# A mixture-of-experts stream on one core: a ring of four places with one used once, in place of five

## The chip, the core and the metric

One core of a Trainium2 chip runs the whole program in one launch. TensorE (PE) multiplies into PSUM (eight banks of 128 x 512 fp32), VectorE (DVE), ScalarE (ACT) and GpSimd (POOL) work between SBUF and PSUM, and SyncE (SP) issues most of the transfers; all engines follow their own list of instructions and meet through semaphores. The metric is the time of one execution in microseconds (us) on the device, the median of several runs.

## The reference, cut to what matters

256 tokens of width 1024 pass one layer. Its first part (three small mixers: a state space model, a windowed mean and a short convolution, then a projection back to 1024) is the same in both kernels. Its second part is a mixture of 32 experts:

```python
logits = h @ router_w + router_b
top_vals, top_idx = lax.top_k(logits, 4);  gates = softmax(top_vals)
# for every token and each of its 4 experts e:
gu = h @ w_gate_up[e] + b_gate_up[e]                # 1024 -> 2048
gate = minimum(gu[:1024], 7.0);  up = clip(gu[1024:], -7.0, 7.0)
act = gate * sigmoid(1.702 * gate) * (up + 1.0)
y = act @ w_down[e] + b_down[e]                     # 1024 -> 1024
# x = x + sum of the four y, weighted by the gates; out = rmsnorm(x, final_norm)
```

All numbers are fp32. The weights of the experts are 32 x 12.6 MB = 403 MB, read once.

## The kernel before

The experts run in 16 pairs, T = 0 to 15. A pair's weights come as six **units** of 8192 columns in 128 partitions, 4 MB each: four for gate and up (two halves of the depth for each of the two experts), two for down. Units are counted through: pair T has units 6T to 6T + 5; unit 95 is the last. The buffer `ring` holds five units; `slot(n)` is place n mod 5. SP issues the loads one after the other in `stream`: for unit n it waits on `unit_used`, which TensorE raises at the end of each unit, until unit n - 5 is used. The first five units go into memory that the first part of the program also uses, so they wait for marks of that part (`front_used`, `yt_full`, `xo_full`); `FRONT_UNITS` is what TensorE adds to `unit_used` there. The last unit comes in four pieces (`PIECES`), each with its own semaphore.

TensorE's order in a pair is written out by hand in `experts`: bias products for gate and up (L1482); the first expert's 64 products of 64 rows by 512 columns (`gate_up`, L1450, units 0 and 1 of the pair); two transposes (L1493); the second expert's first half (unit 2); the turn of the first expert's activations (`turn_act`, L1461); the second half (unit 3); bias products for down (L1506); the first expert's down (`down`, L1467, unit 4) with the second turn in its middle; the gather of the next pair's tokens (L1437) or, in the last pair, two products that spread the final norm's row over the partitions (L1517); the second expert's down (unit 5); and four scatter products (L1537) that spread the weighted results over the 256 tokens. DVE and ACT work on the activations beside it: ACT copies the results of down for half the columns (`y_out`, L729), DVE the other half (L1100), and DVE adds the scatter products to the sums in `acc` (L1121).

Fifteen pairs run in a hardware loop of three turns of five pairs (`LOOPS`, `TURN`) on each of SP, PE, DVE and ACT; pair 15 stands behind the loop. Behind it the final norm: ACT squares each quarter of `acc` with a running sum (L757) and takes roots (L762), DVE adds a bias (L1155) and makes reciprocals, POOL and DVE multiply by the norm row (L567, L1158), ACT and DVE by the reciprocal (L767, L1176), and SP and ACT store the four quarters. A second round for experts with over 64 tokens stands behind a branch; with this input it is not taken.

Of the kernel before, what the change touches and what calls it, by code (L numbers as in the profile page):

```python
# [28 lines left out]
P = 128  # L29
# [20 lines left out]
RING = 5  # L50
# [3 lines left out]
FRONT_UNITS = 5  # L54
PAIR_UNITS = 6
TURN = 5
LOOPS = 3
LAST = TURN * LOOPS
ROUND_UNITS = 100
PIECES = ((0, 3), (3, 6), (6, 7), (7, 8))  # L60
# [11 lines left out]
SC_BANK = (6, 7, 0, 1)  # L72

# [7 lines left out]
class Signals:  # L81


    def __init__(self, sem):
# [17 lines left out]
        self.last_piece = [sem(f"last_piece{i}") for i in range(3)]  # L102
# [14 lines left out]
        self.hc_ready = sem("hc_ready")  # L117
# [99 lines left out]
        self.sqrt_loaded = sem("sqrt_loaded")  # L217
# [4 lines left out]
        self.fin_m0 = sem("fin_m0")  # L222
# [13 lines left out]
def build_program(nc, x_tok, x_t, consts, cols, ssm, w_in, w_glu, w_out, b_gu, w_gu, w_dn, b_dn, out):  # L236
    ctx = ExitStack()
    with ctx:  # L238
# [6 lines left out]
        ring = sb("ring", RING * UNIT)  # L245
# [63 lines left out]
        def sq_half(n):  # L309
            return at(ring, UNIT + 512 * n, 512)  # L310
# [61 lines left out]
        landed = [sem(f"landed{i}") for i in range(RING)]  # L372
# [17 lines left out]

        def slot(n):
            return at(ring, (n % RING) * UNIT, UNIT)

# [8 lines left out]
        def base_units(r, t):  # L402

            return r * ROUND_UNITS + t * (TURN * PAIR_UNITS)

# [18 lines left out]
        def _(sync):  # L424
# [14 lines left out]
            def stream(r, t, p, last=False):  # L439


                for u in range(PAIR_UNITS):
                    n = PAIR_UNITS * p + u
                    sync.wait_ge(s.unit_used, base_units(r, t) + n + 1)
                    if p == 0:
                        if u == 0:
                            sync.wait_ge(s.front_used, 3)
                        elif u == 1:
                            sync.wait_ge(s.yt_full, 2)
                        elif u == 2:  # L450
                            sync.wait_ge(s.xo_full, 8)
                        elif u == 3:
                            sync.wait_ge(s.front_used, 6)
                        elif u == 4:
                            sync.wait_ge(s.front_used, 7)
                    if u < 4:
                        src = w_gu[bass.ds(t * (4 * TURN) + (4 * p + u), 1), :, :]
                    else:
                        src = w_dn[bass.ds(t * (2 * TURN) + (2 * p + u - 4), 1), :, :]
                    src = src.rearrange("e p f -> p (e f)")  # L460
                    if last and u == 5:
                        for i, (k0, k1) in enumerate(PIECES):
                            sync.dma_start(slot(n)[:, D * k0:D * k1], src[:, D * k0:D * k1]).then_inc(
                                s.last_piece[i] if i < 3 else landed[n % RING], 16)
                    else:
                        sync.dma_start(slot(n), src).then_inc(landed[n % RING], 16)

            def all_pairs(r):
                with sync.Fori(0, LOOPS) as t:
                    for p in range(TURN):  # L470
                        stream(r, t, p)
                stream(r, LOOPS, 0, True)

            all_pairs(0)
            sync.wait_ge(s.flag_ready, 1)
            more = sync.value_load(flag[0:1, 0:1], min_val=0, max_val=1)
            with sync.If(more > 0):
                with sync.Fori(1, ROUNDS) as r:
                    for n in range(PAIRS * PAIR_UNITS, ROUND_UNITS):
                        sync.wait_ge(s.unit_used, r * ROUND_UNITS + (n + 1 - ROUND_UNITS))  # L480
                        sync.dma_start(slot(n), w_dn[0, :, :]).then_inc(landed[n % RING], 16)
                    all_pairs(r)
            for sig, n, i, h in ((s.fin_act, 1, 0, 0), (s.fin_dve, 1, 1, 0), (s.fin_dve, 2, 0, 1)):
# [7 lines left out]
        def _(pool):  # L491
# [79 lines left out]
        def _(act):  # L571
# [142 lines left out]
            def experts(r, t, p, last=False):  # L714
# [12 lines left out]
                def y_out(i):  # L727
                    act.wait_ge(s.unit_used, FRONT_UNITS + base_units(r, t) + PAIR_UNITS * p + 5 + i)
                    A(ysb[64 * i:64 * i + 64, 0:512], ps[0:64, Y_BANK[i], :], ACT.Copy).then_inc(s.y_free, 1)  # L729
# [4 lines left out]
                if last:  # L734
                    act.wait_ge(s.fn_full, r + 1)
                    A(gsb, ps[:, 4, :], ACT.Copy)
                    A(tsb, ps[:, 5, :], ACT.Copy).then_inc(s.fn_ready, 1)
# [10 lines left out]
            more = act.value_load(flag[0:1, 0:1], min_val=0, max_val=1)  # L748
# [3 lines left out]
            A(ff_sd, epsc, ACT.Sqrt).then_inc(s.sqrt_loaded, 1)  # L752
            act.wait_ge(s.sqrt_loaded, 1)
# [896 lines left out]
```

## Time and profile before

| | us |
|---|---|
| three runs | 1052.59 (median), 1052.13, 1052.67 |
| the profiled execution | 1052.21 |
| its span, first to last instruction | 1050.0 |
| TensorE busy | 980.4 (93%) |
| TensorE idle ahead of products of gate and up, for a load of weights | 19.4 |
| the same ahead of products of down | 13.4 |
| bytes moved | 421.8 MB, 402 GB/s in the mean |

The page cuts the span into 40 slices of 26.25 us and gives for each the share of busy time in tenths, and the bytes that the DMA engines moved in GB/s. A timeline lists groups of one line's instructions with their start and length; in brackets stands the idle time ahead of them and what ended it. Times are us from the start of the span. A matmul of fp32 with 512 columns shows as two records, so "x64" are 32 products. A load's "landing" is the time from its issue to the last of its sixteen counts.

### The profile page before, as it was taken

To read this page: it belongs to the slowest core of one execution; us is meant where nothing else is said; L and a number is where in the kernel's file an instruction comes from. 1 tells how busy PE (TensorE), PEld (TensorE's weight loads), DVE (VectorE), ACT (ScalarE), POOL (GpSimd) and SP (SyncE) were. 2 spreads that over 40 slices of the span, in tenths; PEclk is the share of its full clock that TensorE was granted. 3 is DMA by queue.
4 is the path that set the end of the run, shared out by engine and by line. 5 is a ranking of instruction groups with operands and counts; after the bars stand their busy time and mean duration, and the time that the engine had idled before them with its cause. 6 is when DMAs were issued, how large, how long until landed. Compare 5 with 4: busy or idle time off the path is not lost. (4 is left out here: it accounts for less than half of the span.)

```text
span 1050.0 us, 12954 instructions
## 1 busy us (share of the span) xinstructions
PE 980.4 (93%) x5476; PEld 405.5 (39%) x5476; DVE 276.0 (26%) x591; ACT 121.3 (12%) x213; POOL 49.7 (5%) x38
## 2 busy tenths in 40 slices
PE   8999999999999998999979999889989999989996
PEld 6876534343434332432424333323424332423322
DVE  6874413131212221212222122212222131221122
ACT  3334300000000000101000000001000000000003
POOL 1960000000000000000000000000000000000000
PEclk9999999999999998999999999989999999999999
DMA  9549789999999999999999999999999999999992
GB/s 358 197 167 423 316 338 424 434 433 426 436 428 433 433 425 433 431 430 429 433 431 430 429 435 433 428 429 434 428 434 428 434 433 425 436 428 431 433 405 80
DMA packets 21113, 421.79 MB, mean 402 GB/s; under 512 B 2432, under 2 KB 2560, under 8 KB 8512
## 3 DMA queue, kind: packets, MB, share of 16 engines
q1 hardware_dynamic: 19472, 417.59, 93.1%
q10 hardware_dynamic: 1280, 1.77, 0.5%
q0 software_dynamic: 304, 1.57, 0.4%
q8 instruction: 48, 0.79, 0.3%
q14 instruction: 9, 0.07, 0.0%
HBM read 418.70 MB, written 1.05 MB: 400 GB/s over the span
## 5 line engine op out<-in xcount | busy, mean ns | idle before, releaser
L1450 PE MATMUL ps<-ring,arena 128*64 128x512 f32 x2048 | 456.9, 602 | 19.5 <-DMA ring<-w_gu 19.4
L1450 PEld LDWEIGHTS ps<-ring,arena 128*64 128x64 f32 x2048 | 144.3, 138 | 310.9 <-issue 287.3
L1467 PE MATMUL ps<-ring,arena 128*64 128x512 f32 x1024 | 230.3, 597 | 13.5 <-DMA ring<-w_dn 13.4
L1103 DVE TENSOR_SCALAR arena<-ps 128x512 f32<-128x512 f32 x32 | 22.1, 691 | 459.9 <-PE ps L1450 459.9
L1467 PEld LDWEIGHTS ps<-ring,arena 128*64 128x64 f32 x1024 | 70.7, 137 | 149.7 <-issue 142.9
L1100 DVE COPY arena<-ps 64x512 f32<-64x512 f32 x32 | 22.2, 694 | 197.0 <-PE ps L1467 197.0
L1537 PE MATMUL ps<-arena 128*128 128x512 f32 x128 | 59.1, 605 | 13.9 <-DVE arena L1100 13.9
L1437 PEld LDWEIGHTS ps<-arena,xn 128*128 128x128 f32 x512 | 58.4, 192 | 13.4 <-issue 13.4
L1437 PE MATMUL ps<-arena,xn 128*128 128x128 f32 x512 | 61.4, 278 | 0.9 <-DVE arena L1131 0.9
L1121 DVE TENSOR_TENSOR acc<-ps,acc 128x512 f32<-128x512 f32 x64 | 44.3, 692 | 28.5 <-PE ps L1537 28.5
L567 POOL TENSOR_TENSOR xn<-acc,arena 128x512 f32<-128x512 f32 x2 | 2.5, 1274 | 944.7 <-DVE acc L1121 944.7
L717 ACT ACTIVATE arena<-ps 128x256 f32<-128x256 f32 x16 | 6.1, 383 | 324.7 <-PE ps L1493 324.7
L1537 PEld LDWEIGHTS ps<-arena 128*128 128x128 f32 x128 | 23.0, 189 | 50.9 <-issue 49.2
L729 ACT ACTIVATE arena<-ps 64x512 f32<-64x512 f32 x32 | 18.9, 590 | 203.3 <-PE ps L1467 203.3
L725 ACT ACTIVATE arena<-ps 128x512 f32<-128x512 f32 x32 | 19.1, 597 | 188.6 <-PE ps L1461 188.6
L721 ACT ACTIVATE arena<-arena 128x512 f32<-128x512 f32 x32 | 20.1, 630 | 130.9 <-DVE arena L1103 130.9
L1092 DVE TENSOR_TENSOR arena<-ps,arena 128x512 f32<-128x512 f32 x32 | 22.1, 691 | 36.7 <-PE ps L1437 36.7
L1220 PE MATMUL ps<-ring 128*128 128x512 f32 x64 | 28.6, 596 | 0.2 <-ACT ring L656 0.2
L1232 PE MATMUL ps<-ring 128*128 128x256 f32 x128 | 28.4, 380 | 0.0
L1482 PE MATMUL ps<-arena 32*64 32x512 f32 x256 | 19.6, 671 | 7.6 <-issue 7.6
L1232 PEld LDWEIGHTS ps<-ring 128*128 128x128 f32 x128 | 24.1, 190 | 3.8 <-issue 0.7
L1461 PEld LDWEIGHTS ps<-arena 128*128 128x128 f32 x128 | 13.4, 140 | 26.0 <-issue 26.0
(255 smaller groups left out, 468.2 us busy)
## 6 DMA issues: line engine op xcount, KB each, us to landing
ring<-w_gu SPq DMA_DIRECT2D x64, 4096.0 KB, 39.3
ring<-w_dn SPq DMA_DIRECT2D x31, 4096.0 KB, 36.4
ring<-w_in SPq DMA_DIRECT2D x5, 1024.0 KB, 16.3
ring<-w_out SPq DMA_DIRECT2D x4, 1024.0 KB, 17.0
ring<-w_dn SPq DMA_DIRECT2D x2, 1536.0 KB, 32.2
ring<-w_in SPq DMA_DIRECT2D x2, 512.0 KB, 5.3
ring<-w_glu SPq DMA_DIRECT2D x1, 1024.0 KB, 17.7
xn<-x_tok POOLq DMA_DIRECT2D x1, 1024.0 KB, 5.4
```

The source lines that it names most:

```text
L721: A(tsb, gsb, ACT.Tanh, scale=ALPHA / 2).then_inc(s.th_ready, 1)
L1092: TT(xtg[:, 4 * b:4 * b + 4, :], r3(ps[:, b, :], 4), nf, ALU.mult).then_inc(s.xtg_ready, 1)
L1100: v.tensor_copy(ysb[64 * i:64 * i + 64, 512:1024], ps[64:P, Y_BANK[i], :]).then_inc(s.y_free, 1)
L1103: TS(gsb, ps[:, 2 + 2 * i, :], LIMIT, None, ALU.min).then_inc(s.g_ready, 1)
L1121: TT(o, ps[:, SC_BANK[n], :], o, ALU.add).then_inc(s.sc_added, 1)
L1220: return mm(ps[:, 2 + n, :], raw[:, k % 4, (n // 2) * P:(n // 2 + 1) * P], r3(wts(unit), 2)[:, k % 2, (n % 2) * 512:(n % 2) * 512 + 512], ...
L1232: last = mm(ps[:, 2 + f // 2, (f % 2) * TOK:(f % 2 + 1) * TOK], r3(wts(2 + k // 2), 2)[:, k % 2, f * P:(f + 1) * P], xg[:, k, :], start=(k ...
L1437: last = mm(ps[:, b, (k % 4) * P:(k % 4 + 1) * P], r3(xn[:, :], NT)[:, i, k * P:(k + 1) * P], sel[:, i].rearrange("p e c -> p (e c)"), sta ...
L1450: last = mm(ps[64 * h:64 * h + 64, 2 + 2 * e + b, :], xtg[:, k, 64 * e:64 * e + 64], r3(slot(n), 4)[:, k % 4, FE * b + 512 * h:FE * b + 51 ...
L1467: last = mm(ps[64 * h:64 * h + 64, Y_BANK[e], :], act_t[e][:, (kf % 4) * P + (kf // 4) * 64:(kf % 4) * P + (kf // 4) * 64 + 64], r3(slot(n ...
L1482: mm(ps[64 * h:64 * h + 64, 2 + g, :], onehot[32 * g:32 * g + 32, h, :], bias[32 * g:32 * g + 32, :], start=True, stop=False, skip_group_c ...
L1537: mm(ps[:, SC_BANK[n], :], scat_t[:, i * P:(i + 1) * P], ysb[:, 512 * h:512 * h + 512], start=True, stop=True).then_inc(s.sc_full, 1)
```

## The change

- **The ring.** `RING` is four. A fifth place (`EXTRA`, same total size) takes unit 4 once; later it holds the final norm's row `fnb` and what ACT's squares write. `place` gives units 5, 6, 7 ... the places 0, 1, 2, 3, 0 ...; `credit` is the count of used units for which a load waits: units 5 to 8 wait for units 0 to 3, unit n from 9 on for unit n - 4.
- **Early units in pieces.** Unit 5 comes in quarters and unit 6 in halves, each issued when the same part of unit 0 or 1 is used (`first_used`).
- **The loop.** Pair 0 stands ahead of the loop and pair 15 behind; the loop has seven turns of two pairs.
- **The last pair.** Units 93, 94 and 95 come in four, three and five pieces (`last_arrived`). The norm row's products move ahead of unit 92, ACT's copy of it ahead of its first tanh. The biases of down move ahead of unit 93 (into other banks, `Y_LAST`), and behind them TensorE adds the old sums: `old_sum` multiplies a quarter of `acc` by the identity into a bank of `SUM_BANK`, three there and the fourth in the middle of unit 94. The scatter products then add to these banks.
- **The end.** DVE's four adds and POOL's two products are gone; ACT squares straight from PSUM, DVE multiplies by reciprocal and norm row in one pass for three quarters; the fourth goes by DVE and ACT. The root's table is loaded in the last pair.

The diff, cut to its core:

```diff
-RING = 5
+RING = 4
...
-FRONT_UNITS = 5
+FRONT_UNITS = 4
...
-TURN = 5
-LOOPS = 3
-LAST = TURN * LOOPS
...
-PIECES = ((0, 3), (3, 6), (6, 7), (7, 8))
+TURN = 2
+LOOPS = 7
+EXTRA = 4
...
+PIECES = {3: ((0, 1), (1, 2), (2, 3), (3, 4)), 4: ((0, 4), (4, 6), (6, 8)), 5: ((0, 2), (2, 4), (4, 6), (6, 7), (7, 8))}
...
+Y_LAST = (2, 3)
+SUM_BANK = (0, 1, 7, 5)
...
+        def place(n):
+            return n if n <= 4 else (n - 1) % RING
         def slot(n):
-            return at(ring, (n % RING) * UNIT, UNIT)
+            return at(ring, place(n) * UNIT, UNIT)
...
+        def credit(r, t, n):
+            return base_units(r, t) + (n + 1 if n < 4 else n if n < 9 else FRONT_UNITS + n - 3)
...
-            def stream(r, t, p, last=False):
-                for u in range(PAIR_UNITS):
-                    n = PAIR_UNITS * p + u
-                    sync.wait_ge(s.unit_used, base_units(r, t) + n + 1)
...
+            def stream(r, t, n):
+                sync.wait_ge(s.unit_used, credit(r, t, n))
+                sync.dma_start(slot(n), source(t, n)).then_inc(landed[place(n)], 16)
+            def early_units(r):
+                for i in range(4):
+                    if i < 3:
+                        sync.wait_ge(s.first_used, 4 * r + (i + 1))
...
+                        sync.wait_ge(s.unit_used, credit(r, 0, 5))
+                    o = slice(HALF * i, HALF * i + HALF)
+                    sync.dma_start(slot(5)[:, o], source(0, 5)[:, o]).then_inc(landed[place(5)], 16)
+                for i in range(2):
+                    if i < 1:
+                        sync.wait_ge(s.first_used, 4 * r + 4)
                     else:
...
+                        sync.wait_ge(s.unit_used, credit(r, 0, 6))
+                    o = slice(2 * HALF * i, 2 * HALF * (i + 1))
+                    sync.dma_start(slot(6)[:, o], source(0, 6)[:, o]).then_inc(landed[place(6)], 16)
...
+            def all_units(r):
+                early_units(r)
+                for n in range(7, 9):
+                    stream(r, 0, n)
                 with sync.Fori(0, LOOPS) as t:
-                    for p in range(TURN):
-                        stream(r, t, p)
-                stream(r, LOOPS, 0, True)
-            all_pairs(0)
+                    for n in range(9, 9 + TURN * PAIR_UNITS):
+                        stream(r, t, n)
+                for u in range(3, PAIR_UNITS):
+                    n = PAIR_UNITS + u
+                    sync.wait_ge(s.unit_used, credit(r, LOOPS, n))
+                    for i, (k0, k1) in enumerate(PIECES[u]):
+                        o = slice(UNIT // (4 if u == 3 else 8) * k0, UNIT // (4 if u == 3 else 8) * k1)
+                        sync.dma_start(slot(n)[:, o], source(LOOPS, n)[:, o]).then_inc(
+                            last_piece(u, i) or landed[place(n)], 16)
...
+            sync.wait_ge(s.front_used, 7)
+            stream(0, 0, EXTRA)
+            all_units(0)
...
-            pool.wait_ge(s.fn_ready, 1)
-            more = pool.value_load(flag[0:1, 0:1], min_val=0, max_val=1)
-            pool.wait_ge(s.fn_ready, more * (ROUNDS - 1) + 1)
-            for h in range(2):
-                pool.wait_ge(s.sc_added, more * (4 * PAIRS * (ROUNDS - 1)) + (4 * PAIRS - 2 + h))
-                tt(at(xn, 512 * h, 512), at(acc, 512 * h, 512), (gsb, tsb)[h], ALU.mult).then_inc(s.fin_m0, 1)
...
+                if last:
+                    act.wait_ge(s.fn_full, r + 1)
+                    A(fnb, ps[:, 0:2, :], ACT.Copy).then_inc(s.fn_ready, 1)
...
+                    A(ff_sd, epsc, ACT.Sqrt)
...
-            for n in range(4):
-                act.wait_ge(s.sc_added, more * (4 * PAIRS * (ROUNDS - 1)) + (4 * PAIRS - 2 + n))
-                A(sq_half(n), at(acc, 512 * n, 512), ACT.Square, accum_out=ff_ss[:, n:n + 1]).then_inc(s.fin_sq, 1)
...
+            def fin_square(n):
+                act.wait_ge(s.sc_full, more * (4 * PAIRS * (ROUNDS - 1)) + (4 * PAIRS - 3 + n))
+                A(sq_half(n), ps[:, SUM_BANK[n], :], ACT.Square, accum_out=ff_ss[:, n:n + 1]).then_inc(s.fin_sq, 1)
...
+            fin_square(0)
+            fin_square(1)
+            fin_sqrt(0)
+            fin_square(2)
+            fin_square(3)
+            fin_sqrt(1)
...
-                for n in range(4):
+                for n in () if last else range(4):
...
+            def fin_out(n):
+                STT(out=at(xn, 512 * n, 512), in0=ps[:, SUM_BANK[n], :], scalar=ff_r[:, n // 2:n // 2 + 1],
+                    in1=fnb[:, 512 * (n % 2):512 * (n % 2) + 512], op0=ALU.mult, op1=ALU.mult).then_inc(s.fin_dve, 1)
...
             fin_bias(0)
+            fin_root(0)
+            fin_out(0)
             fin_bias(1)
...
+            fin_out(1)
+            TT(at(xn, 1024, 512), ps[:, SUM_BANK[2], :], fnb[:, 0:512], ALU.mult).then_inc(s.fin_m1, 1)
             fin_root(1)
...
+            fin_out(3)
...
-            def gate_up(r, t, p, e, k):
+            def gate_up(r, t, p, e, k, last_pair=False):
...
-                if k % 4 == 0:
+                if last_pair and e == 1 and k >= 4:
+                    last_arrived(r, 3, k - 4)
+                elif k % 4 == 0:
                     arrived(r, t, n)
...
+                elif p == 0 and e == 0 and k in (0, 1, 2, 5):
...
+                if last_pair:
+                    for h in range(2):
+                        last = mm(ps[:, h, :], sel16[32 * h:32 * h + 32, :], bdn[32 * h:32 * h + 32, :],
+                                  start=True, stop=True)
+                    last.then_inc(s.fn_full, 1)
...
+                def old_sum(n):
+                    mm(ps[:, SUM_BANK[n], :], ident, at(acc, 512 * n, 512), start=True, stop=False, skip_group_check=True)
+                if last_pair:
+                    down_bias()
+                    pe.wait_ge(s.fn_ready, r + 1)
+                    for n in range(3):
+                        old_sum(n)
...
+                    gate_up(r, t, p, 1, k, last_pair)
+                if not last_pair:
+                    down_bias()
...
                     if kf == 4:
+                        if last_pair:
+                            pe.wait_ge(s.gu_free, 2 * T + 4)
+                            old_sum(3)
                         turn_act(T, 1)
...
+                    if last_pair:
+                        last_arrived(r, 4, kf)
+                    elif kf == 0:
+                        arrived(r, t, PAIR_UNITS * p + 4)
+                    down(p, 0, kf, last_pair)
+                if not last_pair:
                     gather(r, t, p + 1)
...
+                    if last_pair:
+                        last_arrived(r, 5, kf)
+                    down(p, 1, kf, last_pair)
...
-                    mm(ps[:, SC_BANK[n], :], scat_t[:, i * P:(i + 1) * P], ysb[:, 512 * h:512 * h + 512],
-                       start=True, stop=True).then_inc(s.sc_full, 1)
+                    mm(ps[:, (SUM_BANK if last_pair else SC_BANK)[n], :], scat_t[:, i * P:(i + 1) * P],
+                       ysb[:, 512 * h:512 * h + 512], start=not last_pair, stop=True,
+                       skip_group_check=True).then_inc(s.sc_full, 1)
...
+                experts(r, 0, 0)
                 with pe.Fori(0, LOOPS) as t:
-                    for p in range(TURN):
+                    for p in range(1, 1 + TURN):
                         experts(r, t, p)
-                experts(r, LOOPS, 0, True)
+                experts(r, LOOPS, 1, True)
```

The order on SP at the first units. Before, one load stands for every unit (w_gu of gate and up, w_dn of down); the rows are those of units 4 to 6:

```order
L466 DMA ring<-w_dn 128x8192
L444 REGISTER_ALU
L466 ISA [waits unit_used]
L466 DMA ring<-w_dn 128x8192
L444 REGISTER_ALU
L466 ISA [waits unit_used]
L466 DMA ring<-w_gu 128x8192
```

Now, the rows of units 3 to 8 and the loop's start behind them:

```order
L467 DMA ring<-w_gu 128x8192 [waits unit_used,front_used]
L467 DMA ring<-w_dn 128x8192 [waits unit_used,front_used]
L478 DMA ring<-w_dn 128x2048 [waits first_used] x3
L478 DMA ring<-w_dn 128x2048 [waits unit_used]
L485 DMA ring<-w_gu 128x4096 [waits first_used]
L485 DMA ring<-w_gu 128x4096 [waits unit_used]
L467 DMA ring<-w_gu 128x8192 [waits unit_used] x2
L491 UNCONDITIONAL_BRANCH
```

Units 5 and 6 are cut, and the loop begins with unit 9.

The order on TensorE in the last pair, from the second half of its second expert's gate and up (unit 93) through unit 94. Before:

```order
L1450 MATMUL ps<-ring,arena 64x512 [waits landed3]
L1450 MATMUL ps<-ring,arena 64x512 x15
L1502 REGISTER_ALU
L1506 MATMUL ps<-arena 64x512 [waits gu_free]
L1506 MATMUL ps<-arena 64x512 x3
L1509 REGISTER_ALU
L1467 MATMUL ps<-ring,arena 64x512 [waits landed4,t_free]
L1467 MATMUL ps<-ring,arena 64x512 x7
L1461 MATMUL ps<-arena 128x128 [waits t_free,act_ready]
L1461 MATMUL ps<-arena 128x128 x3
L1467 MATMUL ps<-ring,arena 64x512 x8
L1517 MATMUL ps<-arena 128x512 x2
```

Now, from the transposes ahead of unit 92 to the first products of unit 93 (L1510 is gate and up, L1559 the norm row, L1571 the biases of down, L1577 the old sums):

```order
L1555 MATMUL ps<-arena 128x128
L1559 MATMUL ps<-arena 128x512 x2
L1510 MATMUL ps<-ring,arena 64x512 [waits landed3]
L1510 MATMUL ps<-ring,arena 64x512 x15
L1523 MATMUL ps<-arena 128x128 [waits t_free,act_ready]
L1523 MATMUL ps<-arena 128x128 x3
L1571 MATMUL ps<-arena 64x512 [waits gu_free]
L1571 MATMUL ps<-arena 64x512 x3
L1577 MATMUL ps<-acc,arena 128x512 [waits fn_ready]
L1577 MATMUL ps<-acc,arena 128x512 x2
L1510 MATMUL ps<-ring,arena 64x512 [waits loaded2]
L1510 MATMUL ps<-ring,arena 64x512 x3
```

Norm row, biases and three old sums now stand ahead of unit 93.

## Rows read from the trace of the kernel before

**Rows 1.** The page, slices: GB/s moved by the DMA engines.

```profile
GB/s 358 197 167 423 316 338 424 434 433 426 436 428 433 433 425 433 431 430 429 433 431 430 429 435 433 428 429 434 428 434 428 434 433 425 436 428 431 433 405 80
```

**Rows 2.** Timeline of PE, pair 0: start, length, engine, line, operation, [idle before].

```profile
128.81 13.95 PE L1450 MATMUL ps<-ring,arena 128*64 128x512 f32 x64
...
143.06 7.09 PE L1450 MATMUL ps<-ring,arena 128*64 128x512 f32 x32
...
166.46 3.84 PE L1437 MATMUL ps<-arena,xn 128*128 128x128 f32 x32
170.22 7.09 PE L1467 MATMUL ps<-ring,arena 128*64 128x512 f32 x32
...
182.85 13.95 PE L1450 MATMUL ps<-ring,arena 128*64 128x512 f32 x64
```

**Rows 3.** Timeline of PE, units 50 and 56.

```profile
589.84 7.09 PE L1450 MATMUL ps<-ring,arena 128*64 128x512 f32 x32 [0.29 <-DMA ring<-w_gu]
...
648.13 2.37 PE L1450 MATMUL ps<-ring,arena 128*64 128x512 f32 x10 [0.30 <-DMA ring<-w_gu]
```

**Rows 4.** Busy time by stretch; the last three are PE's clock, DMA share, GB/s.

```profile
126.00:137.00 11.00, 11.00 (x71) 4.66 (x71) 1.38 (x2) 0.00 (x0) 0.00 (x0) 1.00 0.01 3
```

**Rows 5.** Line 466 in four stretches: units 4, 5, 10 and 11, issue and landing.

```profile
DMA to landing us min/median/max: 14.8/14.8/14.8
...
DMA to landing us min/median/max: 13.7/13.7/13.7
...
L466 SPq DMA_DIRECT2D ring<-w_dn x1: 333/333/333, 177.5 to 177.5; - x1
...
DMA to landing us min/median/max: 20.7/20.7/20.7
...
L466 SPq DMA_DIRECT2D ring<-w_dn x1: 333/333/333, 190.2 to 190.2; - x1
```

**Rows 6.** Timeline of PE, the last pair from unit 92 on.

```profile
1001.08 7.09 PE L1450 MATMUL ps<-ring,arena 128*64 128x512 f32 x32 [0.44 <-DMA ring<-w_gu]
...
1010.66 8.78 PE L1450 MATMUL ps<-ring,arena 128*64 128x512 f32 x32 [1.91 <-DMA ring<-w_gu]
...
1028.24 1.13 PE L1517 MATMUL ps<-arena 32*128 32x512 f32 x4
1029.30 7.09 PE L1467 MATMUL ps<-ring,arena 128*64 128x512 f32 x32
1037.19 3.70 PE L1537 MATMUL ps<-arena 128*128 128x512 f32 x8 [0.80 <-DVE arena L1100]
```

**Rows 7.** Line 463, the four pieces of unit 95: issues (ns, first and last), landing.

```profile
L463 SPq DMA_DIRECT2D ring<-w_dn x4: 328/428/432, 993.4 to 994.8; - x4
...
DMA to landing us min/median/max: 30.6/34.2/35.4
```

**Rows 8.** Line 485, three stores of the output: issues (ns, first and last), landing.

```profile
L485 SPq DMA_DIRECT2D out<-xn x3: 347/397/451, 1045.5 to 1046.3; - x3
...
DMA to landing us min/median/max: 2.1/2.5/3.3
```

**Rows 9.** Line 1541, TensorE's branch at the loop's end: ns min, median, max.

```profile
L1541 PEldq COMPARE_BRANCH  x3: 83/7012/7052, 394.5 to 981.8; - x3
```

**Rows 10.** Timeline of PE, first units of pairs 4 and 5, a jump between.

```profile
344.99 13.95 PE L1450 MATMUL ps<-ring,arena 128*64 128x512 f32 x64
...
403.80 15.50 PE L1450 MATMUL ps<-ring,arena 128*64 128x512 f32 x64
```

**Rows 11.** Groups by line behind the last expert: busy us, mean ns of one.

```profile
L757 ACT ACTIVATE ring<-acc 128x512 f32<-128x512 f32 x4 | 2.5, 622 | 0.1
...
L1158 DVE TENSOR_TENSOR xn<-acc,ps 128x512 f32<-128x512 f32 x2 | 1.3, 677 | 0.0
...
L762 ACT ACTIVATE arena<-arena 128x1 f32<-128x1 f32 x2 | 0.6, 295 | 2.1 <-DVE arena L1155 2.1
```

**Rows 12.** Busy time by stretch, in unit 93: PE's clock is the third last.

```profile
1012.00:1014.00 2.00, 2.00 (x8) 0.73 (x6) 0.00 (x0) 0.00 (x0) 0.00 (x0) 0.50 0.90 385
```

More of the change, by code:

```diff
@@ L101, in __init__ @@
         self.unit_used = sem("unit_used")
-        self.last_piece = [sem(f"last_piece{i}") for i in range(3)]
+        self.first_used = sem("first_used")
         self.sq_x = sem("sq_x")
@@ L371, in build_program @@
         s = Signals(sem)
-        landed = [sem(f"landed{i}") for i in range(RING)]
+        landed = [sem(f"landed{i}") for i in range(RING + 1)]
         loaded = [sem(f"loaded{i}") for i in range(FRONT_LOADS)]
@@ L478, in _ @@
                 with sync.Fori(1, ROUNDS) as r:
[L479 to L483, printed above, removed]
+                    sync.wait_ge(s.unit_used, r * ROUND_UNITS)
+                    sync.dma_start(at(ring, 3 * UNIT, UNIT), w_dn[0, :, :]).then_inc(landed[3], 16)
+                    for n in range(EXTRA):
+                        stream(r, 0, n)
+                    sync.wait_ge(s.fn_ready, r)
+                    stream(r, 0, EXTRA)
+                    all_units(r)
+            for sig, n, i, h in ((s.fin_dve, 1, 0, 0), (s.fin_dve, 2, 0, 1), (s.fin_dve, 3, 1, 1)):
                 sync.wait_ge(sig, n)
@@ L1138, in _ @@
             gathered(0, 0, 0)
+            more = dve.value_load(flag[0:1, 0:1], min_val=0, max_val=1)
             all_pairs(0)
-            more = dve.value_load(flag[0:1, 0:1], min_val=0, max_val=1)
             with dve.If(more > 0):
                 with dve.Fori(1, ROUNDS) as r:
+                    for n in range(4):
+                        dve.wait_ge(s.sc_full, r * (4 * PAIRS) + (n - 3))
+                        v.tensor_copy(at(acc, 512 * n, 512), ps[:, SUM_BANK[n], :]).then_inc(s.sc_added, 1)
                     dve.wait_ge(s.scat_ready, r * PAIRS)
@@ L1427, in arrived, with last_arrived @@
             def arrived(r, t, n):
-                pe.wait_ge(landed[n % RING], (r * (ROUND_UNITS // RING) + t * PAIR_UNITS + n // RING + 1) * 16)
+                m = n if n < 4 else n - 1
+                if n == EXTRA:
+                    pe.wait_ge(landed[EXTRA], r * 16 + 16)
+                else:
+                    cut = {0: 48, 1: 16}.get(place(n), 0) if n > 4 else 0
+                    pe.wait_ge(landed[place(n)], r * (RING_TURNS * 16 + {0: 48, 1: 16}.get(place(n), 0))
+                               + t * (PAIR_UNITS // 2 * 16) + ((m // RING + 1) * 16 + cut))
+            def last_arrived(r, u, k):
+                for i, (k0, k1) in enumerate(PIECES[u]):
+                    if k == k0 and last_piece(u, i):
+                        pe.wait_ge(last_piece(u, i), r * 16 + 32)
+                    elif k == k0:
+                        arrived(r, LOOPS, PAIR_UNITS + u)
             def gather(r, t, p):
@@ L1551, in _ @@
                 with pe.Fori(1, ROUNDS) as r:
-                    for n in range(PAIRS * PAIR_UNITS, ROUND_UNITS):
-                        pe.wait_ge(landed[n % RING], r * (16 * ROUND_UNITS // RING))
-                        mm(ps[:, 3, 0:128], slot(n)[:, 0:128], slot(n)[:, 0:128], start=True,
-                           stop=True).then_inc(s.unit_used, 1)
+                    pe.wait_ge(landed[3], r * (16 * RING_TURNS))
+                    idle = at(ring, 3 * UNIT, P)
+                    mm(ps[:, 4, 0:P], idle, idle, start=True, stop=True).then_inc(s.unit_used, 1)
                     pe.wait_ge(s.sc_added, r * (4 * PAIRS) + 1)
```

148 lines of the change are left out of this document (61 added, 87 removed).

## The prediction

> **What bounds the kernel now.** I read the slices of the page first [rows 1]: from the seventh slice on 424 to 436 GB/s are moved, with 405 in the last but one, and TensorE is busy 93% of the span, so two resources are near their end and the pace of each decides. TensorE's own pace is that of the first pairs [rows 2]: pair 0 starts its first unit at 128.81 us, pair 1 at 182.85, so 54.04 us for six units, with no wait for weights. The stream's pace shows where TensorE waits for it [rows 3]: at 589.84 and, one pair later at the same unit, at 648.13; 58.29 us a pair, 9.715 us for each 4 MB. The stream is slower by 4.25 us a pair. TensorE starts behind it, works that off, and from the middle of the kernel on the end of the stream sets the end.
>
> Then, where did the stream stop? Between 126 and 137 us it moved 3 GB/s [rows 4]: all five slots held weights not yet used, and unit 5 waited for unit 0. It was issued at 136, alone, and landed 13.7 us later [rows 5]: 9.7, and 4.0 for a start from rest. From then on the queue never ran dry; unit 10 landed at 177.5 + 20.7 = 198.2 [rows 5].
>
> Last, the end [rows 6]: TensorE waits for units 92 (0.44 us) and 93 (1.91), and then no more: units 94 and 95 keep it busy until 1029.30 + 7.09 = 1036.39, while the last piece of 95 landed at 994.8 + 35.4 = 1030.2 [rows 7], six us earlier. From the first scatter product at 1037.19 to the end of the span at 1050.0 it is 12.8 us.
>
> **The change, part by part.**
>
> *Early pieces: the stream restarts earlier.* The first quarter of unit 5 goes out when the first quarter of unit 0 is used, at 128.81 + 1.9 = 130.7 in place of 135.9, where unit 0 ends. Units 5 to 8 then land some 5 us earlier than now, unit 8 near 130.7 + 4.0 + 4 x 9.715 = 173.6. TensorE doesn't come to unit 5 before 170.22, so this alone moves nothing.
>
> *Ring of four: the stream stops again.* Unit 4's place is not used again. Units 5 to 8 follow units 0 to 3, as before; from unit 9 on each load waits for the unit four before it, not five. Unit 9 waits for unit 5, which ends at 170.22 + 7.09 = 177.31 [rows 2]: the load that goes out at 177.5 now [rows 5] waits for the same. Nothing is queued then (unit 8 landed at 173.6), so it lands at 177.5 + 13.7 = 191.2. Unit 10 waits for unit 6, the release of the load at 190.2 [rows 5], one us before 191.2, and lands at 203.9. Unit 11, released near 196.8, is queued 7 us ahead and needs no restart. What the early pieces gained is gone at unit 9, and the stream stands 203.9 - 198.2 = **5.7 us later** than before. Bounds: with 2.1 us for a restart (the shortest landing of an output, taken as latency alone [rows 8]) instead of 4.0, 3.8 us; with 14.8 for 13.7 (unit 4, whose queue also had nearly run dry, and which shared the engines with small loads [rows 5]), 6.8. I take 5.7, since unit 5, a 4 MB load from rest, is the nearest row.
>
> *Loop of two pairs: six jumps back in place of two.* A jump holds TensorE's sequencer 7.0 us [rows 9]. Of this TensorE loses 6.3: the first units of pairs 4 and 5 lie 403.80 - 344.99 = 58.81 apart, not 54.04, and the two units there take 15.50 instead of 13.95 [rows 10]. The cover is the slack of 4.25 a pair, 8.5 a turn of two pairs: TensorE still meets the stream in each turn, and what it loses costs nothing. If it lost more than 8.5, the rest would be on the path. The tightest place is the first jump: unit 18 ends at 128.81 + 3 x 54.04 + 7.09 + 6.3 = 304.3, so unit 22, which takes its slot, may move from 308.3 (4.0 later), and the stream is busy until 203.9 + 11 x 9.715 = 310.8: it holds by 2.5 us. SP, DVE and ACT make their jumps while they wait for TensorE; that costs nothing as long as they are shorter than those waits.
>
> *Last pair: longer by what is put in.* TensorE's chain starts at unit 88, the last for which it waits in pair 14, and reaches unit 92 with 0.44 us to spare [rows 6]. All of that moves by 5.7. In front of unit 92 now stand the two products of the final norm (1.06 us, from 1028.24 to 1029.30): start at 1001.08 - 0.44 + 5.7 + 1.06 = 1007.4, after the landing (1006.7). From here TensorE waits no more. In pair 0, without waits, unit 2 to the end of unit 5 is 143.06 to 177.31, 34.25 us [rows 2]; the gather goes (166.46 to 170.22, 3.76), the four old sums come (shaped like the four scatter products, 3.70 with the run-out [rows 6]; 3.5 taken): 34.0. The last expert ends at 1041.4 in place of 1036.39: **+5.0**. The pieces of units 93 to 95 gain nothing: TensorE reaches unit 93 some 11 us after 1007.4, when it has landed (1016.4), and the last rows at 1040.5, when the stream ended at 1035.9. ACT's copy of the norm row, and the tanh that it delays by a us, are covered by unit 92's 7.09; its table load by unit 95. If that cover were gone, the copy would cost about 1.2.
>
> *Behind the last expert: shorter by 3.2.* Now each product is added on DVE, then squared on ACT, and POOL, DVE and ACT scale. Then: the fourth sum is there 3.7 us after the first product begins [rows 6], its square takes 0.62, the root 0.30 [rows 11]; DVE has by then written the first block and the third product and goes on with the last half. Square to 4.3, root to 4.8 with a read of the sum, reciprocal and hand-overs to 5.9 (DVE is busy until 5.7 with three passes of about 0.7 [rows 11]), last half 0.75: 6.7. Two outputs leave together; with 2.5 to land (now 2.1 to 3.3, the last issued at 1046.3 [rows 8]) and the 0.4 that lie between the last landing and the end, it is 9.6 against 12.8. Bounds: 8.8 (landing 2.1, hand-overs free) to 10.5 (landing 3.3).
>
> **Sum.** Span 1050.0 + 5.0 - 3.2 = 1051.8. The profiled execution took 1052.21, 2.2 more than its span; the median of the runs is 1052.59, 0.4 above it: 1051.8 + 2.2 + 0.4 = **1054.4** us, +0.17%. A measurement of this kernel can tell about 0.2% (2.1 us, here 1054.7) from no change. With the bounds of the restarts (-1.9, +1.1) and of the tail (-0.8, +0.9) the forecast's own range is 1051.7 to 1056.4.
>
> **Rules weighed.** The four pieces of the last unit landed from 993.4 + 30.6 to 994.8 + 35.4: 6.2 us for the last 2.5 of 4 MB, the stream's pace [rows 7]; pieces in a queue cost nothing here. The Trainium skill ("SBUF — State Buffer", section "The DMA setup-cost knee") speaks against cutting: about 2 us fixed for every transfer, so few large ones; its figure would put, as an estimate, 12 us on the six extra pieces at the end. By that rule the change is slower; the rows don't agree with it for queued pieces.
>
> The branch row shows 7.0 us for the jump over five pairs and 83 ns for the one not taken [rows 9]. The Trainium skill ("Runtime: NRT & Kernel Launch", section "Instruction fetch mechanics") says that a taken branch stalls for a fetch if its target lies outside the window held. By that rule a shorter body may jump for less; no row here shows one. It makes rival 2 less likely.
>
> **Rivals.**
> 1. *The clock falls in the last chain* (slower). After the 1.91 us ahead of unit 93 the granted clock fell to 0.50, 1.2 GHz [rows 12], and the unit took 8.78 instead of 7.09 [rows 6]. The waits ahead of units 50 and 92 [rows 3, 6] ended without a fall. Where a later landing follows, it hides the loss; at unit 88's wait or behind it nothing would: 1054.4 + 1.7 = 1056.1. That place decides.
> 2. *A jump loses more than 8.8 us* (slower). Unit 22 then starts late, and TensorE alone comes to pair 15 later than the stream allows, which is 1001.08 - 0.44 - 14.25 (two units, as in [rows 2]) + 5.7 = 992.1: at 10 us a jump 128.81 + 15 x 54.04 + 60 = 999.4, so 7.3 us, 1061.7. Against it: the jump shown lost 6.3.
> 3. *Pieces pay a fixed price* (slower): six extra ones at 2.1 us [rows 8] end the stream at 1035.9 + 12.6 = 1048.5, TensorE 0.9 behind it, 8.0 later than forecast: 1062.4. Against it: the 6.2 us above.
> 4. *Restarts cost 2.1 us* (no difference): 1.9 less, 1052.5.
> 5. *The stream doesn't stop at unit 9 and the early gain stays* (the pieces do what they can; faster): the chain moves by -5 in place of +5.7, 1043.7. Against it: unit 5 ends 4 us after unit 8 has landed.
>
> **How the numbers follow.** Forecast 0.66, of which a third, 0.22, lies above 1054.7 (from there to 1056.4 is that share of its own range); rivals 1 to 5: 0.10, 0.07, 0.03, 0.11, 0.03. Slower by over 0.2%: 0.22 + 0.10 + 0.07 + 0.03 = 0.42. Within: 0.44 + 0.11 = 0.55. Faster: 0.03. The range takes in the forecast's own, rivals 1 and 4, and a little of both together: 1051.4 to 1057.2; rivals 2, 3 and 5 are left out.
>
> **What would show it.** Right: no data moves for 5 to 7 us before about 179 and for some 2 us near 190; units 9 and 10 land 13.7 after issue; TensorE waits neither for unit 92 nor for any piece; the last expert ends near 1041, 5 us behind the stream; from the first scatter product to the end 9.6. Wrong: loads are queued at 175 us, or TensorE waits for a piece in the last pair, or pair 14 doesn't wait for weights at all (then the jumps set the end), or the clock is at 0.50 in the last pair.

## The result, and the profile after

The kernel after the change takes **1048.69 us** (median of 13 runs, 1047.9 to 1051.1) against 1052.57 before (13 runs, 1052.07 to 1054.66): ratio 0.9967, 95% interval 0.9959 to 0.9975. It is faster by 0.33%; the forecast was 1054.4, slower by 0.17%, and the time lies below the range of 1051.4 to 1057.2. The profiled execution took 1050.09 us, with a span of 1048.3; its first unit landed 2.1 us later than in the execution shown of before.

The page of after, its span and the slices of GB/s, which answer to [rows 1]:

```profile
span 1048.3 us, 12955 instructions
GB/s 346 210 129 435 344 359 322 380 438 422 437 433 429 436 425 438 429 431 435 426 438 426 435 434 428 438 424 438 429 433 435 426 438 429 431 434 428 438 414 178
```

Four slices in a row, the fifth to the eighth (105 to 210 us), are below 400 where before has two (105 to 157 us): the stream stops again there, as forecast. Line 467 of after, issue and landing of units 9, 10 and 92 ([rows 5] have units 10 and 11 of before):

```profile
L467 SPq DMA_DIRECT2D ring<-w_gu x1: 348/348/348, 179.9 to 179.9; - x1
...
DMA to landing us min/median/max: 12.7/12.7/12.7
...
L467 SPq DMA_DIRECT2D ring<-w_dn x1: 342/342/342, 192.4 to 192.4; - x1
...
DMA to landing us min/median/max: 13.3/13.3/13.3
...
L467 SPq DMA_DIRECT2D ring<-w_gu x1: 333/333/333, 972.1 to 972.1; - x1
...
DMA to landing us min/median/max: 30.7/30.7/30.7
```

Unit 9 lands 12.7 after its issue and unit 10 13.3, where a unit in a running stream needs 9.7 behind the one before it. Busy time by stretch (columns as in [rows 4]): the DMA engines move nothing for the first microsecond shown and are busy for half of the next four, while TensorE works through most of it.

```profile
177.00:178.00 1.00, 1.00 (x8) 0.37 (x6) 0.00 (x0) 0.00 (x0) 0.00 (x0) 1.00 0.00 0
178.00:182.00 4.00, 3.20 (x12) 1.09 (x9) 1.05 (x2) 0.59 (x1) 0.00 (x0) 1.00 0.49 131
```

The last pair on PE answers to [rows 6]:

```profile
1002.47 1.13 PE L1559 MATMUL ps<-arena 32*128 32x512 f32 x4
1003.53 7.09 PE L1510 MATMUL ps<-ring,arena 128*64 128x512 f32 x32
...
1014.92 7.09 PE L1510 MATMUL ps<-ring,arena 128*64 128x512 f32 x32
1021.84 3.60 PE L1529 MATMUL ps<-ring,arena 128*64 128x512 f32 x16
...
1026.86 10.52 PE L1529 MATMUL ps<-ring,arena 128*64 128x512 f32 x48
1038.18 3.70 PE L1614 MATMUL ps<-arena 128*128 128x512 f32 x8 [0.80 <-DVE arena L1143]
```

No product of the last pair waits for a weight; from 1003.53 to 1026.86 + 10.52 = 1037.38 it is 33.85 us. The table has each stretch of the two profiled executions, as forecast and as found. A landing is issue plus time to landing of that unit's load: unit 0 at 86.58 and 88.69, unit 10 at 198.18 and 205.78, unit 92 at 1001.03 and 1002.77 us.

| stretch | before, us | after, us | change | forecast |
|---|---|---|---|---|
| span start to landing of unit 0 | 86.58 | 88.69 | +2.1 | 0 |
| unit 0 to unit 10 (early pieces, ring) | 111.60 | 117.09 | +5.5 | +5.7 |
| **unit 10 to unit 92 (82 units of stream)** | **802.85** | **796.99** | **-5.9** | **0** |
| landing of unit 92 to its first product | 0.05 | 0.76 | +0.7 | +0.7 |
| that to the end of the last expert | 35.31 | 33.85 | -1.5 | -1.3 |
| from there to the end of the span | 13.61 | 10.92 | -2.7 | -3.2 |
| span | 1050.0 | 1048.3 | -1.7 | +1.8 |

Every stretch that the prediction priced came within 0.5 us. The first, which the change doesn't touch, differs between executions: unit 0 landed between 86.2 and 88.8 in all those of this text. Without it the span is 3.8 us shorter, about what the medians say (3.9). The third was held for unchanged and gave 5.9 us. In 82 units, 797.0 is 9.72 each, the pace that [rows 3] gave; it is *before* that was slower than its own pace. Line 466 of before, units 25 and 26:

```profile
L466 SPq DMA_DIRECT2D ring<-w_gu x1: 332/332/332, 312.5 to 312.5; - x1
...
DMA to landing us min/median/max: 31.4/31.4/31.4
...
L466 SPq DMA_DIRECT2D ring<-w_gu x1: 333/333/333, 320.1 to 320.1; - x1
...
DMA to landing us min/median/max: 35.0/35.0/35.0
```

They landed at 343.9 and 355.1, 11.2 apart and not 9.7, with both long in the queue. Four of the 82 landings were so, 1.5 us each; after has none of that size (one is 0.45 us too long). What differs in the queues are two lines of the DMA section, the instruction packets between 130 and 1000 us (packets, MB, share of 16 engines), before and after:

```profile
q8 instruction: 35, 0.57, 0.3%
q14 instruction: 3, 0.02, 0.0%
```

```profile
q8 instruction: 7, 0.11, 0.1%
q14 instruction: 2, 0.02, 0.0%
```

And TensorE's branch at the loop's end, which took 7012 ns at its median [rows 9]:

```profile
L1620 PEldq COMPARE_BRANCH  x7: 76/208/232, 288.7 to 983.7; - x7
```

Instructions come as packets through the same 16 DMA engines as the weights, and q8 goes with TensorE's code, 10,968 of the 12,955 instructions of after: whole executions have 20, 24, 28 and 45 packets of q8 where 4, 6, 8 and 16 pairs stand written out (after and, below, e4, e5, e1). The theory (**instructions**): a loop of five pairs was fetched anew in each turn, one of two pairs is fetched once and stays, and the stream pays for the fetching. The rivals: the **jumps** (their 7 us and the clock behind them), the **early pieces**, and the **last pair**.

### The profile page after: what moved, and what is told of

Its sections match the earlier page's. It is cut to its first block, busy times and chain, and to the rows that moved or that the text cites. A ratio compares the mean times of both kernels' runs of the same rounds, so it can differ in the third digit from the quotient of the medians.

```text
span 1048.3 us, 12955 instructions
## 1 busy us (share of the span) xinstructions
PE 985.5 (94%) x5484; PEld 408.9 (39%) x5484; DVE 273.7 (26%) x587; ACT 120.8 (12%) x211; POOL 47.2 (4%) x36
## 4 chain that ended last, share of the span: by engine, by line
PE 64%; DMA 30%; DVE 4%; ACT 1%; issue 1%; SPq 0%; DVEq 0%; ACTq 0%
PE ps L1529 22%; PE ps L1510 22%; DMA ring<-w_gu 17%; DMA ring<-w_dn 13%; PE ps L1495 6%; PE ps L1614 3%; PE ps L1276 2%; PE ps L1264 2%; PE ps L1523 1%; PE ps L1571 1%; PE ps L1544 1%; DMA xn<-x_t 1%; DVE arena L1143 1%; PE ps L1409 1%; PE ps L1301 0%
## 5 line engine op out<-in xcount | busy, mean ns | idle before, releaser
L1510 PE MATMUL ps<-ring,arena 128*64 128x512 f32 x2048 | 460.2, 605 | 25.8 <-DMA ring<-w_gu 25.7
L1510 PEld LDWEIGHTS ps<-ring,arena 128*64 128x64 f32 x2048 | 145.2, 139 | 319.6 <-issue 287.0
L1164 DVE TENSOR_TENSOR acc<-ps,acc 128x512 f32<-128x512 f32 x60 | 41.5, 692 | 26.8 <-PE ps L1614 26.8
L1149 DVE SCALAR_TENSOR_TENSOR arena<-arena 128x512 f32<-128x512 f32 x32 | 22.2, 692 | 4.8 <-ACT arena L754 1.7
L1151 DVE SCALAR_TENSOR_TENSOR arena<-arena 128x512 f32<-128x512 f32 x32 | 22.1, 692 | 1.1
## 6 DMA issues: line engine op xcount, KB each, us to landing
ring<-w_dn SPq DMA_DIRECT2D x9, 1024.0 KB, 22.8
```

The lines of the kernel that those rows point to most:

```text
L1149: STT(out=tsb, in0=tsb, scalar=1.0, in1=gsb, op0=ALU.add, op1=ALU.mult).then_inc(s.h_ready, 1)
L1164: TT(o, ps[:, SC_BANK[n], :], o, ALU.add).then_inc(s.sc_added, 1)
L1510: last = mm(ps[64 * h:64 * h + 64, 2 + 2 * e + b, :], xtg[:, k, 64 * e:64 * e + 64], r3(slot(n), 4)[:, k % 4, FE * b + 512 * h:FE * b + 51 ...
```

## The experiments

The runs of before taken beside these had medians of 1052.2 to 1052.4 us. "Stream" is the time from the landing of unit 10 to that of unit 92 in the profiled execution, "packets" the instruction packets (q8 + q14) from 130 to 1000 us. A ratio is to the runs of before taken beside the run.

| run | us (median) | ratio to before, 95% | stream | packets |
|---|---|---|---|---|
| before | 1052.57 | | 802.9 | 35 + 3 |
| after | 1048.69 | 0.9959 to 0.9975 | 797.0 | 7 + 2 |
| e1 loop written out | 1052.96 | 0.9999 to 1.0017 | 801.1 | 32 + 5 |
| e2 before + early pieces | 1049.80 | 0.9964 to 0.9985 | 803.3 | 35 + 4 |
| e3 no early pieces | 1048.62 | 0.9948 to 0.9975 | 797.5 | 7 + 2 |
| e6 loop of four pairs | 1054.24 | 1.0007 to 1.0025 | 803.0 | 36 + 4 |
| e4 five places, then four | 1040.41 | 0.9868 to 0.9899 | 800.3 | 11 + 2 |
| e5 five places longer | 1041.70 | 0.9881 to 0.9912 | 798.6 | 15 + 3 |
| e7 e4, no early pieces | 1043.52 | 0.9907 to 0.9934 | 798.2 | 11 + 2 |
| e8 last units whole | 1050.11 | 0.9970 to 0.9988 | 796.9 | 7 + 2 |
| e9 GpSimd, written out, longer | 1121.87 | 1.0650 to 1.0679 | 827.9 | 6 + 50 |
| e10 GpSimd, in a loop, longer | 1122.95 | 1.0650 to 1.0679 | 797.1 | 7 + 3 |
| e11 GpSimd, written out | 1071.55 | 1.0168 to 1.0196 | 819.9 | 6 + 38 |
| e12 GpSimd, in a loop | 1048.78 | 0.9955 to 0.9979 | 796.8 | 7 + 3 |

### No jump at all, and a body of four pairs

```diff
-TURN = 2
-LOOPS = 7
+TURN = 14    # e1;  e6: TURN = 4, LOOPS = 3, three pairs ahead of the loop
+LOOPS = 1
```

> The changed kernel with its loop of two pairs written out: fourteen pairs in a row, no jump on any engine, the same ring, pieces, last pair and end. Theory (instructions): in the kernel before, TensorE's instructions of the five-pair loop were fetched through the DMA engines all the time (35 instruction packets between 130 and 1000 us against 7 after the change), and that cost the weight stream four landings 1.5 us too long, 5.4 us in all; the two-pair body stays where it is, and that is the gain. Written out, every instruction is fetched again though nothing jumps: some 35 packets in that stretch, landings that are 1 to 1.5 us long again, and 1048.7 + 5 = 1053.5 us (1051.5 to 1055). Rival (jumps): what counted were the three jumps of 7.0 us and the clock that fell behind them; with no jump at all the time is that of the changed kernel, 1048.7, or up to 1 us less.

> The changed kernel with a loop of four pairs that turns three times, and three pairs ahead of it, in place of a loop of two that turns seven times; ring, pieces, last pair and end as in the change. TensorE's body is then some 2240 instructions long (1120 in the change, 2800 before). Theory (instructions; a body that fits is kept, one that doesn't is fetched again every turn): if 2240 are too many, 25 to 35 instruction packets fall between 130 and 1000 us, the loop's jump takes microseconds again and the time is 1051 to 1054; if they fit, it is 1048.7 with some 10 packets, of the three pairs ahead of the loop and the first turn. Rival (jumps, by their number): two turns back in place of six, 1048.7 or less whatever is fetched.

Without a jump the gain is gone: 1052.96 us, 4.3 above the change, with 32 packets of q8 and three landings 1.5 us too long. The rival of the jumps falls. With four pairs 36 packets of q8 came and the time was 1054.24 us, just above the 1051 to 1054 expected; the branch was slow again, and four landings were 1.2 to 1.7 us too long, three more 0.3:

```profile
L1620 PEldq COMPARE_BRANCH  x3: 76/5943/7794, 516.9 to 987.8; - x3
```

So a body of two pairs is kept and one of four isn't. On the branch bears a rule of the Trainium skill ("Runtime: NRT & Kernel Launch", section "Instruction fetch mechanics"): a taken branch stalls for a fetch if its target lies outside the window held. The traces agree with it if that window holds two pairs and not four: 208 ns against 5.9 us. The same section of the Trainium skill calls the cost of going on in straight code "mostly hidden" and full unrolling what kernels prefer. It is hidden from TensorE here (pairs 0, 1 and 2 of e1 start 54.0 us apart, as in after), but the stream pays, and the measurement decides: written out, this kernel is 4.3 us slower.

### The early pieces, with the ring of four and of five

e3 loads units 5 and 6 whole in the changed kernel; e2 adds the pieces to the kernel before, in each of its loop's three turns:

```diff
+elif n in (5, 6):
+    parts = {5: 4, 6: 2}[n]
+    for i in range(parts):
+        if i < parts - 1:
+            sync.wait_ge(s.first_used, (r * (LOOPS + 1) + t) * 4 + (i + 1 if n == 5 else 4))
+        else:
+            sync.wait_ge(s.unit_used, base_units(r, t) + n + 1)
+        o = slice(UNIT // parts * i, UNIT // parts * (i + 1))
+        sync.dma_start(slot(n)[:, o], src[:, o]).then_inc(landed[n % RING], 16)
```

> The changed kernel with units 5 and 6 loaded whole, all else as it is. Theory: the ring of four stops the stream between units 6 and 10 however early it starts, because unit 9 has to wait for the fourth unit before it; so the early start is given back and the time is 1048.7 +- 0.5 us. Rival (the early pieces are the gain): 1048.7 + 4.5 = 1053 us.

> The kernel before, ring of five places, with one part of the change alone: units 5 and 6 of every turn are loaded in four and two pieces as the quarters and halves of the place come free. If pieces are free and the ring of five doesn't stop (as the prediction's rival 5 has it), unit 5 is issued some 9 us sooner and lands some 4 to 5 us sooner, unit 6 and all later units likewise, and the whole stream and the end come 4 to 5 us sooner: 1052.6 - 4.5 = 1048.1 us (1047 to 1049.5). Rival (each piece pays a price of its own at its landing, some 2 us): little or nothing is gained, 1051.5 to 1054, the more so since loop turns 2 and 3 cut their units 5 and 6 too.

In the change they give nothing: 1048.62 us. With five places they give 2.6 us against the 1052.38 of before beside e2, less than the 4.5 expected. Unit 10 came 107.7 us after unit 0 in place of 111.6, 0.4 was lost on the way to unit 92, and unit 0 itself landed 1.0 us later in this profiled execution, so unit 92 came 2.4 us sooner. Neither run explains the result; both say that the ring of four, by stopping at units 9 and 10, throws away what the pieces bring.

### Five places first, four later

So a ring that keeps five places until TensorE has caught up should keep the early start and still free the fifth place. e4, cut to its core:

```diff
+FIRST = 3
+FIVE = 17
 def place(n):
-    return n if n <= 4 else (n - 1) % RING
+    return n % 5 if n < FIVE else place(n - 5 if n < FIVE + RING else n - RING)
...
-experts(r, 0, 0)
+for p in range(FIRST):
+    experts(r, 0, p)
```

e5 has FIRST = 5, FIVE = 29; e7 is e4 with units 5 and 6 whole.

> The changed kernel, but the ring keeps five places up to unit 16 and four from then on (the place of unit 16 is the one used no more), with three pairs ahead of a loop of two pairs that turns six times; early pieces, last pair and end as in the change. Theory: the stop at units 9 and 10 is what the ring of four costs and the only reason why the early pieces gain nothing; by unit 17 TensorE has made up its late start and waits for the weights, so that the fourth unit before is used in time and nothing stops. Unit 10 landed 107.7 us after unit 0 with five places and early pieces, 117.1 with the change: 9.4 us sooner, some 1 us given back for the instructions of two more pairs written out. 1048.7 - 8.5 = 1040.2 us (1039 to 1042), faster than both kernels. Rival (the stop only moves to unit 17, where the ring gets smaller): 1046 to 1049.

> As the run with five places up to unit 16, but five up to unit 28, with five pairs ahead of a loop of two that turns five times. Theory: if five places up to unit 16 are already enough for the stream not to stop, twelve units more gain nothing, and 1120 more instructions of TensorE are written out and fetched once, some 10 packets and one more landing that is 1.5 us long: 0.5 to 1.5 us above the run with five up to unit 16, some 1041.2 us. Rival (the stop moves to where the ring gets smaller, and gets shorter there the later it is): 1 to 3 us below that run.

> As the run with five places up to unit 16, but units 5 and 6 are loaded whole. Theory: where the ring doesn't stop the stream, the early pieces keep what they gain; unit 10 landed 111.6 us after unit 0 in the kernel before, 107.7 with early pieces, so this run is 3 to 4.5 us above the one with pieces, some 1044 us. Rival (early pieces gain nothing in any ring that gets to four places): the same time as with pieces.

All three came within 0.5 us of what was expected. **e4 at 1040.41 us beats both kernels**: 12.0 us below before (ratio 0.9884) and 8.3 below the change. Busy time of e4 in two stretches, the same in which the change's stream stopped, and its start of unit 92:

```profile
177.00:182.00 5.00, 4.20 (x18) 1.67 (x24) 2.99 (x5) 0.59 (x1) 0.00 (x0) 1.00 0.99 426
189.50:193.50 4.00, 4.00 (x20) 1.29 (x18) 0.00 (x0) 0.00 (x0) 0.00 (x0) 1.00 1.00 385
```

```profile
994.02 7.09 PE L1509 MATMUL ps<-ring,arena 128*64 128x512 f32 x32 [0.24 <-DMA ring<-w_gu]
```

The DMA engines work through both (0.99 and 1.00; the change has 0.44 in the second), and unit 92's products start at 994.02 in place of 1003.53. The stream doesn't stop where the ring gets smaller either: from unit 15 to unit 90 no unit lands more than 9.9 us behind the one before it. The early pieces are now worth 3.1 us (e7 against e4). The stream from unit 10 on is 3.3 us longer than the change's, in three long landings, with only four more packets of q8, where e5 with eight more lost 1.6: a packet has no fixed price.

### The last pair

```diff
-PIECES = {3: ((0, 1), (1, 2), (2, 3), (3, 4)), 4: ((0, 4), (4, 6), (6, 8)), 5: ((0, 2), (2, 4), (4, 6), (6, 7), (7, 8))}
+PIECES = {3: ((0, 4),), 4: ((0, 8),), 5: ((0, 3), (3, 6), (6, 7), (7, 8))}
```

> The changed kernel with units 93 and 94 of the last pair loaded whole and unit 95 in the four pieces of before. Theory: from unit 92 on TensorE works without waiting and is behind the stream; unit 93 has landed (1012.7) before it gets there (1014.9), unit 94 lands at 1022.6 where TensorE comes to it at 1021.8: 0 to 0.8 us more, 1048.7 to 1049.5. Rival (the cut last units are the gain of the change): 1051 us or more.

The medians differ by 1.4 us, more than expected. The profile shows the wait that was expected and no other:

```profile
1020.90 3.65 PE L1529 MATMUL ps<-ring,arena 128*64 128x512 f32 x16 [0.32 <-DMA ring<-w_dn]
```

From unit 92's first product to the last expert's end it is 34.4 us against 33.85, so 0.5 is shown; the other 0.9 lies within the spread of the change's own runs (1047.9 to 1051.1) and stays open. The pieces at the end are at most 1.4 of the 3.9 us gained.

### Instructions for an engine that has nothing to do

The runs so far change TensorE's program and its fetches together. So GpSimd, which in the change has no work behind 97 us, got operations of no use from 213 us on, once written out and once in a loop.

```diff
+def fill(t):
+    pool.wait_ge(s.filled, t + 1)
+    one = ring[0:1, EXTRA * UNIT + 3079:EXTRA * UNIT + 3080]
+    tt(one, one, one, ALU.add)
+    for i in range(99):
+        last = nc.gpsimd.memset(ring[32 * (i % 4):32 * (i % 4) + 1, EXTRA * UNIT + 3080 + i // 4:EXTRA * UNIT + 3081 + i // 4], 0.0)
+    last.then_inc(s.filled, 1)
+for t in range(70):              # e9; e11: 45.  e10, e12: with pool.Fori(0, 70 or 45) as t:
+    fill(t)
```

> The changed kernel, with 7000 one-element fills and additions of no use put on GpSimd from unit 10 on, written out in a row (GpSimd has nothing to do then; the cells lie in the part of the ring's fifth place that nobody reads). A fill of one column took 0.1 us, so they last some 700 us and GpSimd asks for its instructions about as often as TensorE did in the kernel before: some 27 instruction packets of 16 KB more. TensorE's program is untouched. Theory (any instruction packet holds up the stream, 0.17 us each on the average: 35 packets cost 5.9 us from unit 10 to unit 92 before): four or so landings 1.5 us too long again, 1048.7 + 4.6 = 1053.3 us (1051.5 to 1054.5). Rival (what counted is TensorE waiting for its own instructions, not the traffic): 1048.7 +- 0.7 us.

> The same 7000 operations on GpSimd, in a loop of 100 that turns 70 times: the same work beside the stream, without the instructions to fetch. Theory (packets): 7 to 10 instruction packets between 130 and 1000 us as in the change, and its time, 1048.7 +- 0.7 us. Rival (GpSimd's work itself disturbs the others): as slow as the run with the operations written out, 1052 us or more.

Both took over 1120 us (1121.87 and 1122.95), which neither theory had: the operations followed each other every 0.13 us and not every 0.1, and GpSimd itself ended last, at 1118.0 of e9's 1118.6. The stream still answers: 827.9 us written out, 797.0 in the loop. Hence the shorter ones.

> As the run with operations of no use written out on GpSimd, but 4500 of them in place of 7000: at 0.13 us each they end near 800 us, long before the stream does, and so can't set the end themselves. Theory: some 35 packets of 8 KB for GpSimd's instructions (51 beside units 10 to 92 in the longer run, which took 827.9 us from the landing of unit 10 to that of unit 92 against 797.1 with the loop, 0.6 us a packet): the stream from unit 10 to unit 92 takes 797 + 35 x 0.6 = 818 us and the time is 1048.7 + 21 = 1070 us (1065 to 1074). Rival (the longer run was slow because GpSimd ended last): 1048.7 us.

> The same 4500 operations on GpSimd in a loop of 100 that turns 45 times, ending near 800 us. Theory: no packets for GpSimd's instructions after the first turn, 797 us from unit 10 to unit 92, and the time of the changed kernel, 1048.7 +- 0.7 us. Rival (GpSimd's work itself slows the stream): as slow as the run with the operations written out.

1071.55 against 1048.78 us, both as the theory had them, with TensorE's program the same in both and the same work on GpSimd, from 213 to 798 and 797 us. The packets of e11 and then of e12, from 130 to 1000 us:

```profile
q14 instruction: 38, 0.31, 0.1%
q8 instruction: 6, 0.10, 0.0%
```

```profile
q8 instruction: 7, 0.11, 0.1%
q14 instruction: 3, 0.02, 0.0%
```

So fetching holds up the stream for GpSimd's code as for TensorE's: 23.1 us of stream for some 35 packets, and the time follows by 22.8. The long landings of e11 end with GpSimd's work: unit 69, at 800.5, is the last that is 0.5 us or more too long.

## Why the prediction was wrong

- **Early pieces, and the ring of four**: right. Nothing is queued at 177; the restarts cost 12.7 - 9.7 = 3.0 and 3.6 us, where 4.0 was taken, inside the bounds. +5.5 for +5.7; e3 and e4 show the mechanism. One reading was off: the 14.8 us of unit 4, which set the upper bound, owed nothing to small loads; only the end of unit 3 and one instruction packet moved beside it.
- **Loop of two pairs: the step that failed.** "What it loses costs nothing" was worked out for six jumps of 6.3 us, all hidden by the slack. The jumps cost as little as that, and less (208 ns). But the step priced the loop on TensorE alone, and "All of that moves by 5.7" then carried unit 10's delay unchanged to unit 92. What the body's length decides is how often its code is fetched, and fetching takes time from the stream, which was the bound: the 82 units between took 5.9 us less. Counted from unit 0, unit 92 landed 0.4 us earlier (5.5 - 5.9) and not 5.7 later. The missing row was on the page of before, 48 instruction packets of 0.79 MB; their share of 0.3% made it look like nothing. With -5.9 in the sum the forecast would have been 1048.5; and the two runs that have the change with its code fetched all along, e1 and e6 at 1052.96 and 1054.24, lie inside the range of the forecast.
- The Trainium skill's rule on branches, cited above, was weighed, and only made rival 2 less likely; that a shorter body would also fetch less wasn't drawn from it. So no rival stood on this side by this mechanism: rival 5 was the only faster one, and its mechanism didn't happen.
- **Last pair**: right; 33.85 us for 34.0, no wait ahead of unit 92 or a piece. The clock (rival 1) was granted in full from unit 92 to the last expert:

```profile
1003.50:1037.40 33.90, 33.88 (x154) 11.42 (x152) 4.75 (x8) 5.44 (x8) 0.00 (x0) 1.00 0.81 337
```

- **Pieces at a fixed price** (rival 3): no. The twelve pieces of the last three units landed within 1032.46 - 1002.77 = 29.7 us, 9.9 a unit. The Trainium skill ("SBUF — State Buffer", section "The DMA setup-cost knee") puts about 2 us on every transfer, which as an estimate would have been 12 us for the six extra ones; the trace doesn't agree with it for pieces in a running queue, 0.2 us a unit above the 9.7.
- **Behind the last expert**: -2.7 for -3.2. The last stores went out at 1044.4, 6.2 us behind the first scatter product (1038.18) where 6.7 was taken, but the stores took longer to land, 2.7 to 3.7 us where 2.5 was taken:

```profile
L526 SPq DMA_DIRECT2D out<-xn x3: 338/352/493, 1042.2 to 1044.4; - x3
...
DMA to landing us min/median/max: 2.7/2.9/3.7
```

## What to carry to other kernels

Where the weight stream sets the end, compare its real sum over many loads with its pace: 802.9 us against 82 x 9.72 = 797.0 was the hint that something else used the engines. Count the instruction packets per stretch, not their share, and keep a loop's body short enough to stay; code written out is paid by the stream, here on TensorE (4.3 us) and on a GpSimd that had no other work (22.8). And shrink a ring only after the consumer has caught up with its late start: with five places up to unit 16 and four behind, the fifth place still comes free for the norm row, the stream doesn't stop, and early pieces keep 3.1 us.

## What was not expected of the hardware

- A packet for GpSimd (0.31 MB / 38 = 8 KB) costs more than one for TensorE (0.57 MB / 35 = 16 KB): (819.9 - 796.8) / 35 = 0.66 us each, one landing 0.65 us too long for nearly every packet, against (802.9 - 797.0) / 29 = 0.2, as one landing 1.5 us too long for some seven packets. Why stays open.
- Between 130 and 1000 us before fetched some 0.47 MB of instructions more than after (29 packets). At the stream's 430 GB/s that is an estimated 1.1 us; the stream lost 5.9.
